# A decoder layer on eight cores: second feed-forward block with plain float32 matmuls

## The diff under test

The 33 units of the second block are no longer split: TensorE multiplies the plain float32 slot by the plain float32 tokens. The stationary operand has only one column group, of 64 columns, and the result of 64 tokens by 512 features (token-major) stays on 64 partitions; SiLU and product are taken token-major, and the middle is turned to feature-major by two transposes for each up group. The down matmuls take the weight in another order (both halves of the 1024 outputs for one tile of 128 features), write token-major results, and the residual and the gate are turned to token-major by 16 small matmuls after the first up group. The four slots that held the `hi` parts of weights become ring slots once the last split unit is used. (The semaphores of the first slab loads are merged with those of the ring.)

```diff
@@ -59,24 +59,29 @@
 RING = 9
 MORE = 4
 MORE_AT = V_G + 13
+LATE = 4
+LATE_AT = V_U + 8
 ORDER = list(range(RING))
 SLOT_OF, BEFORE = [], []
 for v in range(V_END):
-    k = RING + v - MORE_AT if MORE_AT <= v < MORE_AT + MORE else ORDER.pop(0)
+    if MORE_AT <= v < MORE_AT + MORE:
+        k = RING + v - MORE_AT
+    elif LATE_AT <= v < LATE_AT + LATE:
+        k = RING + MORE + v - LATE_AT
+    else:
+        k = ORDER.pop(0)
     BEFORE.append(max((u for u in range(v) if SLOT_OF[u] == k), default=None))
     SLOT_OF.append(k)
     ORDER.append(k)
 
 
-G_QI, G_QS, G_QD, G_G, G_PS, G_PD, G_O, G_U = 0, 1, 2, 3, 7, 9, 11, 13
-G_D = G_U + UP_PAIRS
+G_QI, G_QS, G_QD, G_G, G_PS, G_PD, G_O = 0, 1, 2, 3, 7, 9, 11
 GROUPS = ([(2 * V_QI, 4, 0), (2 * V_QS, 4, 7), (2 * V_QD, 4, 0)]
           + [(2 * V_G + 4 * g, 4, 3 * (g % 2)) for g in range(4)]
           + [(2 * V_PS + 2 * c, 2, (4, 7)[c]) for c in range(2)]
           + [(2 * V_PD + 2 * c, 2, 3 * c) for c in range(2)]
-          + [(2 * V_O + 4 * c, 4, (4, 7)[c]) for c in range(2)]
-          + [(2 * V_U + 4 * j, 4, j % 2) for j in range(UP_PAIRS)]
-          + [(2 * V_D + UP_PAIRS * c, UP_PAIRS, 6 + c) for c in range(2)])
+          + [(2 * V_O + 4 * c, 4, (4, 7)[c]) for c in range(2)])
+SPLIT_END = 2 * V_U
...
-    if hu < 2 * V_U:
-        return hu < 2 * V_G + 8 or hu % 4 == 3
-    if hu < 2 * V_D:
-        return hu % 2 == 1 and (hu - 2 * V_U) % 16 != 13
-    return (hu - 2 * V_D) % 3 == 1
-
-
-def stage_by_dve(g):
-
-    return G_U <= g < G_D
+    return hu < 2 * V_G + 8 or hu % 4 == 3
...
+        ring_at += [raw_at + (2 + i) * 4 * SLOT for i in range(LATE)]
...
-        silu_own = sb("silu_own", [P, 2, P], at=sc_at + 2048)
-        mid_f = sb("mid_f", [P, UP_PAIRS, P], at=h_at + 10240)
+        silu_tok = sb("silu_tok", [OWN, 2, 256], at=sc_at + 2048)
+        mid_tok = sb("mid_tok", [OWN, 2, 256], at=h_at + 10240)
+        h_tok = sb("h_tok", [P, S], at=h_at + 12288)
+        gate_tok = sb("gate_tok", [P, S], at=h_at + 14336)
...
-        mid_own = sb("mid_own", [P, KF, 2 * OWN], F32R, at=n_hi_at)
+        mid_own = sb("mid_own", [P, KF, OWN], at=n_hi_at)
+        y_tok = sb("y_tok", [P, S], at=n_hi_at + 8192)
...
-        h_out = sb("h_out", [P, KD, OWN], at=n_lo_at + 13312)
+        h_out = sb("h_out", [P, S], at=n_lo_at + 13312)
...
                 elif slot < RING + MORE - 1:
                     sp_q.wait_ge(ysb_mm, 1)
+                elif slot < RING + MORE:
+                    sp_q.wait_ge(yd_mm, 1)
                 else:
-                    sp_q.wait_ge(yd_mm, 1)
+                    sp_q.wait_ge(w_used, SPLIT_END)
...
-            for hu in range(4, 2 * V_END):
+            for hu in range(4, SPLIT_END):
...
             for c in range(2):
                 m = slice(4 * c, 4 * c + 4)
                 to_stage(G_O + c)
-                if c:
-                    his(54, 2)
                 act.wait_ge(h2, c + 1)
                 a.activation(own_sq[:, m, :], h_own[:, m, :], ACT.Square).then_inc(sq2, 1)
-            his(56, 1)
             act.wait_ge(sum2, 1)
             a.activation(std[:], ps[:, 6, 0:OWN], ACT.Sqrt, bias=eps[:]).then_inc(std2, 1)
             a.preload_act_table(ACT.Silu)
-            for c in range(2):
-                m = slice(4 * c, 4 * c + 4)
-                act.wait_ge(n2_step, 6 + c)
-                a.activation(n_own[:, m, 0:OWN], own_n[:, m, :], ACT.Copy).then_inc(n2_hi, 1)
-            his(57, 5)
-
-
-            for j in range(UP_PAIRS + 1):
-                if j < UP_PAIRS:
-                    his(2 * V_U + 4 * j + (9 if j else 8), 3 if j else 5)
-                if j:
-                    act.wait_ge(fold_done, G_U + j)
-                    if j >= 3:
-                        act.wait_ge(u_mul, j - 2)
-                    a.activation(silu_own[:, (j - 1) % 2, :], ps[:, (2, 5)[(j - 1) % 2], 0:P], ACT.Silu).then_inc(u_silu, 1)
-                    his(2 * V_U + 4 * j + (12 if j < UP_PAIRS else 9), 1)
-                    act.wait_ge(u_mul, j)
-                    a.activation(mid_own[:, 2 * j - 2:2 * j, 0:OWN], mid_f[:, j - 1, :].rearrange("p (k q) -> p k q", q=OWN),
-                                 ACT.Copy).then_inc(u_hi, 1)
-            his(2 * V_D + 10, UP_PAIRS - 3)
-            to_stage(G_D)
-            his(2 * V_D + 7 + UP_PAIRS, UP_PAIRS - 7)
-            to_stage(G_D + 1)
+            act.wait_ge(h_turned, 1)
+            a.activation(h_tok[:], ps[:, 3, :], ACT.Copy).then_inc(tok_done, 1)
+            act.wait_ge(gate_turned, 1)
+            a.activation(gate_tok[:], ps[:, 4, :], ACT.Copy).then_inc(tok_done, 1)
+
+            for j in range(UP_PAIRS):
+                act.wait_ge(w_used, 2 * V_U + 4 * j + 4)
+                if j >= 2:
+                    act.wait_ge(u_mul, j - 1)
+                a.activation(silu_tok[:, j % 2, :], ps[0:OWN, j % 2, 0:256], ACT.Silu).then_inc(u_silu, 1)
 
         @block.vector
         def _(dve):
...
-            los(54, 1)
...
+
+            for j in range(UP_PAIRS):
+                dve.wait_ge(u_silu, j + 1)
+                if j >= 2:
+                    dve.wait_ge(u_turned, j - 1)
+                v.tensor_tensor(mid_tok[:, j % 2, :], silu_tok[:, j % 2, :], ps[0:OWN, j % 2, 256:512], ALU.mult).then_inc(u_mul, 1)
+                dve.wait_ge(u_turned, j + 1)
+                v.tensor_copy(mid_own[:, 2 * j:2 * j + 2, :],
+                              ps[:, (2, 5)[j % 2], 0:2 * OWN].rearrange("p (k q) -> p k q", q=OWN)).then_inc(u_mid, 1)
+
+            dve.wait_ge(tok_done, 2)
+            dve.wait_ge(down_own, 1)
             for c in range(2):
-                m = slice(4 * c, 4 * c + 4)
-                dve.wait_ge(n2_hi, c + 1)
-                v.tensor_tensor(n_own[:, m, OWN:], own_n[:, m, :], n_own[:, m, 0:OWN].bitcast(F32), ALU.subtract).then_inc(n2_lo, 1)
-            los(55, 7)
-
-            for j in range(UP_PAIRS + 1):
-                los(2 * V_U + 4 * j + 8, 2 if j < UP_PAIRS else 0)
-                if j < UP_PAIRS:
-                    g = G_U + j
-                    dve.wait_ge(w_used, group_end(g))
-                    dve.wait_ge(fold_done, g - 1)
-                    v.tensor_copy(stage[:, g % 2, :], ps[:, GROUPS[g][2], :]).then_inc(stage_dve, 1)
-                if j == 0:
-                    los(2 * V_U + 10, 2)
-                else:
-                    dve.wait_ge(u_silu, j)
-                    v.tensor_tensor(mid_f[:, j - 1, :], silu_own[:, (j - 1) % 2, :], ps[:, (2, 5)[(j - 1) % 2], P:2 * P],
-                                    ALU.mult).then_inc(u_mul, 1)
-                    if j < UP_PAIRS:
-                        los(2 * V_U + 4 * j + 10, 2)
-                    dve.wait_ge(u_hi, j)
-                    v.tensor_tensor(mid_own[:, 2 * j - 2:2 * j, OWN:], mid_f[:, j - 1, :].rearrange("p (k q) -> p k q", q=OWN),
-                                    mid_own[:, 2 * j - 2:2 * j, 0:OWN].bitcast(F32), ALU.subtract).then_inc(u_lo, 1)
-
-            def last_residual(c):
-                m = slice(4 * c, 4 * c + 4)
-                dve.wait_ge(fold_done, G_D + c + 1)
-                v.tensor_tensor(own_t[:, m, :], ps[:, 3 + c, 0:4 * OWN].rearrange("p (m q) -> p m q", q=OWN),
-                                half_gate[:, 1, m].unsqueeze(2).to_broadcast([P, 4, OWN]), ALU.mult).then_inc(own_scaled, 1)
-                dve.wait_ge(own_scaled, c + 3)
-                v.tensor_tensor(h_out[:, m, :], h_own[:, m, :], own_t[:, m, :], ALU.add).then_inc(h3, 1)
-
-            los(2 * V_D + 8, UP_PAIRS + 1)
-            last_residual(0)
-            los(2 * V_D + 9 + UP_PAIRS, UP_PAIRS - 9)
-            last_residual(1)
+                d = slice(c * HALF, (c + 1) * HALF)
+                for n in range(2):
+                    own = slice(n * OWN, (n + 1) * OWN)
+                    v.tensor_tensor(y_tok[own, d], ps[0:OWN, 6 + n, d], gate_tok[own, d], ALU.mult).then_inc(y_scaled, 1)
+                dve.wait_ge(y_scaled, 2 * c + 2)
+                v.tensor_tensor(h_out[:, d], y_tok[:, d], h_tok[:, d], ALU.add).then_inc(h3, 1)
 
         @block.tensor
         def _(pe):
...
 
-            def middle_fold(j):
+            def up_own(j):
+                for i in range(4):
+                    hu = 2 * V_U + 4 * j + i
+                    pe.wait_ge(*arrived(hu))
+                    for r in range(2):
+                        k = 2 * i + r
+                        if j == 0:
+                            pe.wait_ge(n2_step, 6 + k // 4)
+                        ins = pe.matmul(ps[0:OWN, j % 2, :], own_n[:, k, :], raw_half(hu)[:, r * S:(r + 1) * S],
+                                        start=k == 0, stop=k == KD - 1, skip_group_check=True)
+                    ins.then_inc(w_used, 1)
+
+            def turn_middle(j):
+                pe.wait_ge(u_mul, j + 1)
+                if j >= 2:
+                    pe.wait_ge(u_mid, j - 1)
+                for t in range(2):
```

(70 more changed lines are left out.)

## What the kernel has to compute

```python
def swiglu(x, w1, w3, w2):
    return (jax.nn.silu(x @ w1) * (x @ w3)) @ w2

# D_MODEL 1024, D_FF 2816, 512 tokens, everything float32
n3 = modulate(rmsnorm(h, g_ffn2[l]), sh3, sc3)
h = h + 0.5 * gt3[:, None, :] * swiglu(n3, w1_ffn2[l], w3_ffn2[l], w2_ffn2[l])
```

## Where the time went without the edit

| | before |
|---|---|
| time, median of 3 runs (lowest to highest) | 695.57 us (692.16 to 695.92) |
| span of the profiled execution, slowest core | 694.1 us (cores: 684.6 to 694.1) |
| TensorE matmul busy | 603.1 us (87%) |
| VectorE busy | 463.0 us (67%) |
| ScalarE busy | 291.1 us (42%) |
| GpSimd busy | 231.8 us (33%) |
| HBM read | 137.72 MB, 199 GB/s over the span |

### Profiler output for the unedited kernel

How to read it: one execution, slowest core, us unless ns; L and a number is a source line. 1 busy time by engine, 2 the same in 40 slices (tenths; PEclk the granted TensorE clock), 3 DMA queues, 4 the chain that set the end, 5 groups by cost and what they waited for, 6 DMA issues and landing times.

```text
span 694.1 us, 8656 instructions; the slowest of 8 cores (684.6 to 694.1 us)
## 1 busy us (share of the span) xinstructions
PE 603.1 (87%) x2881; PEld 494.8 (71%) x2881; DVE 463.0 (67%) x553; ACT 291.1 (42%) x369; POOL 231.8 (33%) x165
## 2 busy tenths in 40 slices
PE   0277999999999999989999998979999966778677
PEld 0155888888777877878888898967987844567556
DVE  3997656456746566561212159887877889999986
ACT  4433322133113312221211245677557868457571
POOL 2475010111111111100000055786522436867661
PEclk9999999999999999999999999999999997888989
DMA  8982877767666756656556300294129999798600
GB/s 242 330 248 76 228 186 209 221 204 233 222 211 214 249 205 230 226 182 229 181 182 216 124 26 1 83 304 160 63 81 305 334 343 327 253 336 288 220 0 17
DMA packets 23516, 138.55 MB, mean 200 GB/s; under 512 B 2736, under 2 KB 2992, under 8 KB 10416
## 3 DMA queue, kind: packets, MB, share of 16 engines
q1 hardware_dynamic: 15408, 108.63, 47.8%
q0 software_dynamic: 8064, 29.36, 12.9%
HBM read 137.72 MB, written 0.26 MB: 199 GB/s over the span
## 4 chain that ended last, share of the span: by engine, by line
PE 43%; DMA 19%; DVE 18%; issue 12%; ACT 6%; POOL 1%; DVEq 0%; SPq 0%; ACTq 0%; POOLq 0%
DMA ada_ring<-ada_rest 17%; PE ps L1194 8%; PE ps L1196 8%; PE ps L1195 8%; DVE ring_lo L948 5%; PE ps L1366 4%; PE ps L1367 4%; DVE ada_ring L802 3%; DVE slab L802 3%; PE ps L1375 2%; DMA slab<-ada_head 2%; ACT w_hi L575 2%; PE ps L1305 2%; PE ps L1307 2%; PE ps L1306 2%
## 5 line engine op out<-in xcount | busy, mean ns | idle before, releaser
L1194 PE MATMUL ps<-n_hi,w_hi 128*128 128x512 f32 x368 | 147.2, 400 | 27.4 <-POOL n_lo L437 23.3
L1195 PE MATMUL ps<-n_lo,w_hi 128*128 128x512 f32 x368 | 145.1, 394 | 0.0
L1196 PE MATMUL ps<-n_hi,w_lo 128*128 128x512 f32 x352 | 139.2, 395 | 0.0
L829 DVE TENSOR_TENSOR w_lo<-raw,w_hi 128x2048 fp32r<-128x2048 f32 x30 | 68.7, 2290 | 88.4 <-ACT w_hi L529 88.4
L802 DVE SCALAR_TENSOR_TENSOR ada_ring<-ada_ring,sc 128x1024 f32<-128x1024 f32 x56 | 67.7, 1222 | 72.3 <-DMA ada_ring<-ada_rest 72.1
L1194 PEld LDWEIGHTS ps<-n_hi,w_hi 128*128 128x128 f32 x368 | 70.1, 191 | 49.3 <-issue 35.3
L463 POOL TENSOR_TENSOR ring_lo<-ring,w_lo 128x1024 fp32r<-128x1024 f32 x28 | 77.7, 2783 | 61.6 <-ACT w_lo L575 61.5
L459 POOL DMA_DIRECT2D ada_ring<-ada_rest x56 | 29.8, 532 | 202.9 <-DVE ada_ring L802 202.6
L529 ACT ACTIVATE w_hi<-raw 128x2048 fp32r<-128x2048 f32 x32 | 61.1, 1910 | 79.7 <-PE ps L1196 79.4
L1195 PEld LDWEIGHTS ps<-n_lo,w_hi 128*128 128x128 f32 x368 | 70.3, 191 | 14.5 <-issue 0.2
L463 POOL TENSOR_TENSOR ring_lo<-ring,w_hi 128x1024 fp32r<-128x1024 f32 x23 | 64.8, 2822 | 39.7 <-ACT w_hi L575 39.7
(11 more groups left out here) (268 smaller groups left out, 981.3 us busy)
## 6 DMA issues: line engine op xcount, KB each, us to landing
ring<-stream SPq DMA_DIRECT2D x59, 1024.0 KB, 8.8
ada_ring<-ada_rest POOLq DMA_DIRECT2D x56, 512.0 KB, 5.8
raw<-up SPq DMA_DIRECT2D x22, 1024.0 KB, 6.9
raw<-down SPq DMA_DIRECT2D x11, 1024.0 KB, 5.1
slab<-ada_head SPq DMA_DIRECT2D x8, 1024.0 KB, 27.9
h<-xT SPq DMA_DIRECT2D x2, 1024.0 KB, 8.5
ring<-xw SPq DMA_DIRECT2D x1, 800.0 KB, 8.1
sc<-c_rows SPq DMA_DIRECT2D x1, 512.0 KB, 11.8
```

The source lines that it names most:

```text
L829: v.tensor_tensor(w_lo[u % 2][:], raw[u % 2][:], w_hi[u % 2][:].bitcast(F32), ALU.subtract).then_inc(lo_done, 1)
L1194: pe.matmul(dst, whi, xhi, start=first, stop=False, skip_group_check=True)
L1195: pe.matmul(dst, whi, xlo, start=False, stop=False, skip_group_check=True)
L1196: return pe.matmul(dst, wlo, xhi, start=False, stop=last, skip_group_check=True)
```

## On the chip

New time over old: 1.0107, so slower.

| | before | after |
|---|---|---|
| median time | 695.75 us (692.16 to 696.33, 4 runs) | 702.87 us (700.65 to 704.14, 4 runs) |
| ratio to before, 95% interval | | 1.0107 [1.008, 1.0135] |
| span of the profiled execution, slowest core | 694.1 us | 701.3 us |
| TensorE matmul busy | 603.1 us (87%) | 639.8 us (91%) |
| VectorE / ScalarE / GpSimd busy | 463.0 / 291.1 / 231.8 us | 361.0 / 225.4 / 150.9 us |

The changed kernel is about 7 us slower, though three engines lost 249 us of work between them (102.0, 65.7 and 80.9 us). TensorE's busy time rose by 37 us.

A forecast was written before the change was run, and what follows sets the result against it. The prediction took TensorE to become the second block's limit: start 574.5 + 116 + 9 + 2 = 701.5 us for its last matmul, about 12.5 us later; with an end perhaps 1 us shorter, about 12 us more: 707 us, range 695 to 716.

The forecast's parts named there:

- Splitting sets the pace before the change: Second block before the change: low-part splits of 2.2 and 2.9 us per half unit keep VectorE and GpSimd busy; TensorE waits.
- 132 plain matmuls at 0.88 us, 116 us: Second block after the change: 88 up and 44 down plain float32 matmuls of 512 columns cost TensorE 116 us.
- the 2 us allowed for the lower clock at the start: Second block's first matmuls after the pause run at the lower clock, adding another 2 us.
- Small float32 matmuls, about 9 us: Second block: 16 for turned residual and gate plus 22 transposes, about 0.25 us each, add about 9 us.
- A start 3 us earlier: Entry to second block: unsplit own tokens (about 1 us) and shorter h_own scaling save 3 us, start at 574.5 us.
- An end 1 us shorter: Behind the block's last matmul: without stage copy and fold, the end is perhaps 1 us shorter.
- The stream keeps up: Weight stream in the second block should keep up with one unit in 3.5 us.
- The case for 693 us: Second block: most small matmuls hide in waits, float32 pass nearer 0.84 us, start at 571 us; faster given 0.11.

## Review

### Why the prediction was right in direction, and 4 us too high

The prediction was 707 us, slower, in a range of 695 to 716 us; measured were 702.87 us against 695.75 us. **Main cause:** the change removes a limit, the splits, that cost the second feed-forward block 37 us, and puts in its place plain float32 matmuls that, with the small matmuls and transposes around them, cost TensorE 48 us more than the pairs of float32r matmuls and the folds they replace. The block gets 11.2 us longer; it starts 3.8 us earlier and the end behind it is 0.3 us shorter, which leaves the 7 us. Two runs show the two sides. With the splits of the kernel before cut from 1024 to 64 columns and everything else left, the block took 74.1 us instead of 111.4 us and the kernel 654.94 us. With each plain float32 matmul of the changed kernel made one bfloat16 pass (the lower half of every weight left out), the kernel took 653.41 us. Each of the two took some 40 us less than the kernel before, one without the work of the splits, the other without the price of plain float32; with the plain matmuls the block takes 122.6 us, 48.5 us more than the 74.1 us.

- *Splitting sets the pace before the change.* Right. With half of the block's large matmuls left out, the kernel before became only about 4 us faster: TensorE's wait for the stage copy behind VectorE's splits rose from 16.1 to 23.5 us, and its mean granted clock in the block fell from 0.86 to 0.67. The prediction named the split operations as the wait; the larger part of the wait (16.1 of 23.4 us) reached TensorE by the copy that queued behind them. It did not name GpSimd's part in VectorE's pace: the VectorE split that began at 616.82 us, 0.1 us after a GpSimd split of 2.39 us, took 3.35 us, and the next one of the same shape, at 620.89 us with GpSimd idle, 1.21 us. How much of the 37 us hangs on that was not tried.
- *132 plain matmuls at 0.88 us, 116 us.* Right. The groups of 8 took 7.01 us, 0.88 us each, and the down matmuls 0.86 us. With the 2 us allowed for the lower clock at the start, the prediction had 118 us; the block less its small matmuls and transposes took 122.6 - 5.3 = 117.3 us. The price came from four matmuls of the same shape elsewhere in the kernel before, and held for 132 in a row. The Trainium skill, page "FP8 and Floating Point Precision", section "TensorE Precision Notes", says that true float32 takes four passes through the array. The trace shows two records for a matmul rather than four, but the time agrees roughly: 0.86 to 0.88 us against 0.23 us for one float32r matmul is a ratio of 3.7 to 3.8.
- *Small float32 matmuls, about 9 us.* This step failed. The term was priced too high: they took at most 2.35 us for the 16 of residual and gate and about 0.27 us for each of 11 pairs of transposes, 2.35 + 2.9 = 5.3 us, 3.7 us less. They came to 0.15 and 0.13 us each. The price of 0.25 us each was read off a fold of four in 1.00 us, which is a duration up to the end of the last matmul; the next matmul started 0.81 us after the fold, so that its own price was 0.20 us. For the rest the fold was not the same operation: each of its two records loads 128 columns of weights (191 ns in the changed kernel), a matmul of the 16 loads 64 columns for each of two records (137 ns), and a transpose stands as one record with one load (137 ns). How much each of these differences is worth was not tried.
- *A start 3 us earlier.* Right in kind, 3.8 us in the profiled execution. From the start of the last large matmul of the projection ahead to the block's first matmul it is 7.83 instead of 10.65 us, 2.8 us less; the other 0.9 us is that this execution came to that point earlier. With the splits of the kernel before cut to 64 columns, and the own tokens still split, the same distance was 8.88 us: 1.8 us of the gain go with the wide splits, and the other 1.0 us with the split of the own tokens. The scaling of the own tokens fell from 2.38 to 0.43 us. In the kernel before it ran from 570.40 to 572.78 us, beside a GpSimd split from 570.05 to 572.50 us. The Trainium skill, page "SBUF — State Buffer", section "SBUF: two separate sides", says that VectorE and GpSimd share a port pair: a VectorE operation with two inputs in SBUF and a GpSimd operation that reads SBUF shut each other out, and whichever starts first holds the pair for its whole instruction. These times agree with that: the scaling has two such inputs, started 0.35 us after the split and ended 0.28 us after it. With the splits 64 columns wide the scaling took 0.42 us; what held it was not tried apart from this.
- *An end 1 us shorter.* It was 0.3 us shorter, 4.9 instead of 5.2 us: the stage copy and the fold went, but VectorE now has four products and two sums in a row behind the last matmul.
- *The stream keeps up.* Right. TensorE never waited for weights in the block, and with the four late ring slots taken away the ratio to the kernel before was 1.0092 [1.0064, 1.012] instead of 1.0107 [1.008, 1.0135], so these slots do nothing that can be measured.
- *The case for 693 us: small matmuls hidden in waits, 0.84 us for a plain matmul, a start at 571 us.* It did not come. After its first matmul TensorE had no wait in the block in which anything could hide, the plain matmuls took 0.86 to 0.88 us, and the block started at 573.8 us.

By the profiled executions the last matmul ended at 696.4 us, where 701.5 us had been forecast: 3.7 us by the small matmuls, 0.7 us by the start and 0.7 us by the large ones. Against these 5.1 us stands the end behind it, 0.7 us longer than forecast.

### What to carry to other kernels

Before taking work off the busiest engines, price what the freed stage will be bound by next: here each pair of float32r matmuls (2 x 0.23 us) became one plain float32 matmul (0.87 us), so that the new limit was longer than the old one although 249 us of work on three engines had gone. Read such a price from the distance of starts of the same operation with the same stationary shape: that of the 132 large matmuls, read so, held (0.88 us), and that of the small ones, read from a duration of another operation, was 0.25 us where 0.13 to 0.15 us were measured. A run that makes the suspected work short but leaves its waits in place tells quickly what the stage would cost without it.

### What the runs showed of the hardware

A plain float32 matmul of 512 columns stands as two records of about 0.43 us each at clock 1.00, the same distance that one float32r matmul has at the lower clock level (at 577.53 us and after in the kernel before, 0.43 us). In the profiled execution the granted clock of the slowest core was 1.00 from 580 to 696 us, and that of each of the eight cores 1.00 from 580 to 690 us; a run of 116 us of such matmuls did not lower it there. In the run with one bfloat16 pass TensorE waited for weights between pieces of four matmuls, and the granted clock was at its lower level, 0.50, from 600 to 640 us. By the waits it cost little or nothing, as TensorE still waited for the stream before every piece but one there.
